# Count products of the top-k search: other waits, another place, one pass, and a loop over heads written out

## What was changed

The count product (`totals`) moves from the second quarter of the gate tile to the end of the first. It waits for the previous head's values to be evacuated from the bank, no longer for `prob_lo`. Its operands become fp32r copies (`sample_ones`, `counts`) instead of float32 ones. VectorE reads the sums (`read_totals`) before it makes `prob_lo`, and copies each count to `counts`. `values` no longer waits for the next count. TensorE's loop over heads 1 to 15 becomes straight-line code. The last head's transposes are issued three quarters into the first tail tile. The rounds that list the chosen keys are spread over four tail tiles from the second on, not three. The first tile after the sample attention does the products of the high weights first, and waits for each part of its input in them.

```diff
+    counts = at("counts", A0 + 768 + 4 * 472, [P, 4], F32R)
...
+    sample_ones = at("sample_ones", TAIL + 3232, [P, P], F32R)
...
-            v.tensor_reduce(count3, over[:], AX.X, ALU.add).then_inc(S("count_ready"), 1)
+            step(v.tensor_reduce(count3, over[:], AX.X, ALU.add))
+            v.tensor_copy(counts[:, 0:3], count3).then_inc(S("count_ready"), 1)
+
+        def read_totals(hp1):
+            dve.wait_ge(S("total_ready"), hp1)
+            step(v.tensor_scalar(reached, ps[:, 3, 0:3], float(TOPK_S), None, ALU.is_ge))
 
         def first_bits():
-            step(v.tensor_scalar(reached, ps[:, 3, 0:3], float(TOPK_S), None, ALU.is_ge))
...
         def two_bits(n):
-            step(v.tensor_scalar(reached, ps[:, 3, 0:3], float(TOPK_S), None, ALU.is_ge))
...
             kv = h // 4
+            if not first:
+                read_totals(h)
...
             if first:
                 dve.wait_ge(S("tables_landed"), 14 * 16)
+                v.tensor_copy(counts[:], wiq[:, 0:4])
+                step(v.tensor_copy(sample_ones[:], same_sample))
                 count_over(first_candidates)
             else:
                 prob_low(h)
-                dve.wait_ge(S("total_ready"), h)
...
         def count_at_bound():
-            dve.wait_ge(S("total_ready"), HEADS)
+            read_totals(HEADS)
...
             if n == 2:
                 chosen_codes()
+                chosen_rounds(range(0, 3))
             if n == 3:
-                chosen_rounds(range(0, 5))
+                chosen_rounds(range(3, 8))
                 first_places()
             if n == 4:
-                chosen_rounds(range(5, 11))
+                chosen_rounds(range(8, 13))
             if n == 5:
-                chosen_rounds(range(11, LIST // 8))
+                chosen_rounds(range(13, LIST // 8))
...
             if hi_first:
                 pe.wait_ge(hi_ready[p], q + p)
                 for k in range(KT):
+                    if parts is not None:
+                        pe.wait_ge(parts, k + 1)
...
         def totals(hp1):
-            pe.wait_ge(S("pt_dve"), hp1)
+            if hp1 > 1:
+                pe.wait_ge(S("attn_evac"), hp1 - 1)
             pe.wait_ge(S("count_ready"), hp1)
-            mm(ps[:, 3, 0:3], same_sample, count3, start=True, stop=True).then_inc(S("total_ready"), 1)
+            mm(ps[:, 3, 0:4], sample_ones[:], counts[:], start=True, stop=True).then_inc(S("total_ready"), 1)
 
         tile(Q_C, 1, N_C)
         logits(0)
-        with pe.Fori(1, HEADS) as h:
+        for h in range(1, HEADS):
             tile(Q_C + h, 0, N_C + h)
             transpose_prob(h)
-            tile(Q_C + h, 1, N_C + h, between=lambda part: totals(h) if part == 1 else None)
-            pe.wait_ge(S("count_ready"), h + 1)
+            tile(Q_C + h, 1, N_C + h, between=lambda part: totals(h) if part == 0 else None)
             values(h)
             logits(h)
-        tile(*tail_tile(0), N_D)
-        transpose_prob(HEADS)
+        tile(*tail_tile(0), N_D, between=lambda part: transpose_prob(HEADS) if part == 2 else None)
         values(HEADS)
...
-        tile(Q_F2, 0, N_F2, parts=S("att_split"))
+        tile(Q_F2, 0, N_F2, parts=S("att_split"), hi_first=True)
```

More of the change, by code:

```diff
@@ L1681, in body_c @@
                 evac(h - 1, h)
-        chain.enter(0, 0, 6)
+        chain.enter(0, 0, 8)
         body_c(0, first=True)
         chain.leave(1)
-        chain.enter(0, 0, 14)
+        chain.enter(0, 0, 15)
         body_c(1, second=True)
@@ L1689, in _ @@
         with dve.Fori(2, HEADS) as h:
-            chain.enter(h, 2, 12)
+            chain.enter(h, 2, 13)
             body_c(h)
```

## What the kernel has to compute

```python
def _indexer_topk(qi, wi, ki, q_pos, topk):
    s = jnp.einsum('bqhd,bsd->bqhs', qi, ki, preferred_element_type=jnp.float32)
    score = jnp.einsum('bqh,bqhs->bqs', wi.astype(jnp.float32), jax.nn.relu(s))
    k_pos = jnp.arange(ki.shape[1], dtype=jnp.int32)
    causal = k_pos[None, :] <= q_pos[:, None]
    score = jnp.where(causal[None], score, -jnp.inf)
    _, idx = lax.top_k(score, topk)
    valid = idx <= q_pos[None, :, None]
    return idx, valid

def _gathered_attention(q, k_sel, v_sel, valid):
    ...
    p = jax.nn.softmax(logits, axis=-1).astype(v_sel.dtype)
    o = jnp.einsum('btngj,btjnd->btngd', p, v_sel)
    return o.reshape(b, t, ATT_WIDTH)

# in _project_in: z = h @ w_in, with h (520, 2048) and w_in (2048, 13456)
```

## The kernel as it stood

| | |
|---|---|
| time, median of 3 runs | 1953.98 us (1951.19 to 1958.31) |
| the profiled execution: its time / its span | 1951.91 us / 1950.1 us |
| TensorE busy | 1873.0 us, 96% |
| VectorE busy | 1074.3 us, 55% |
| GpSimd busy | 770.3 us, 40% |
| ScalarE busy | 609.6 us, 31% |
| mean granted TensorE clock | 0.992 |
| chain that ended last | TensorE 83%, VectorE 11%, issue 2% |
| DMA for instructions (q8) | 81 packets, 1.33 MB |

### Its profile

The page is one execution under the profiler, slowest core; times in us unless marked ns, Lnnn a source line. Parts: engine busy times, 40 slices in busy tenths (PEclk is TensorE's granted clock), DMA queues, the critical chain, the costliest instruction groups (busy, mean ns, idle before and its releaser), DMA issues.

```text
span 1950.1 us, 34530 instructions
## 1 busy us (share of the span) xinstructions
PE 1873.0 (96%) x14209; PEld 1746.6 (90%) x14209; DVE 1074.3 (55%) x1786; ACT 609.6 (31%) x831; POOL 770.3 (40%) x656
## 2 busy tenths in 40 slices
PE   7999999999999999989899898999999999999997
PEld 5779999999999998989899898999999999987775
DVE  4468878775888566455555545458414211153333
ACT  4344444443333343323232232311213211132223
POOL 2220000004555655444454444434767443444442
PEclk9999999999999999999999999999999999999999
DMA  9983453545444445232222323243486666544333
GB/s 343 374 274 104 116 156 115 147 120 141 108 108 108 125 138 165 65 97 75 70 75 70 90 55 97 65 139 94 139 272 222 212 200 197 152 133 151 108 108 131
DMA packets 335256, 275.91 MB, mean 141 GB/s; under 512 B 10211, under 2 KB 276895, under 8 KB 333823
## 3 DMA queue, kind: packets, MB, share of 16 engines
q1 hardware_dynamic: 320447, 242.51, 41.7%
q0 software_dynamic: 5632, 16.78, 2.5%
q10 hardware_dynamic: 9072, 15.10, 2.4%
HBM read 252.56 MB, written 22.26 MB: 141 GB/s over the span
## 4 chain that ended last, share of the span: by engine, by line
PE 83%; DVE 11%; issue 2%; DMA 1%; ACT 1%; POOL 1%; DVEq 0%; SPq 0%; ACTq 0%; POOLq 0%
PE acc L2055 45%; PE ps L2621 9%; PE ps L2105 7%; PE acc L2105 7%; PE ps L2068 1%; PE acc L2039 1%; PE ps L2375 1%; DVE qiT L1358 1%; PE ps L2250 1%; PE ps L2391 1%; DVE q_lo L1362 1%; DVE q_hi L1361 1%; POOL wlo L693 1%; PE acc L2612 1%; PE ps L2561 1%
## 5 line engine op out<-in xcount | busy, mean ns | idle before, releaser
L693 POOL TENSOR_TENSOR wlo<-raw,whi 128x512 fp32r<-128x512 f32 (+1 forms) x492 | 632.3, 1316 | 895.0 <-ACT whi L824 894.7
L2055 PE MATMUL acc<-act_hi,whi 128*128 128x260 f32 (+1 forms) x2560 | 561.5, 294 | 5.9 <-DVE act_lo L1296 2.5
L2055 PE MATMUL acc<-act_hi,wlo 128*128 128x260 f32 (+1 forms) x2560 | 548.7, 289 | 0.0
L2055 PE MATMUL acc<-act_lo,whi 128*128 128x260 f32 (+1 forms) x2560 | 548.5, 289 | 0.0
L824 ACT CAST whi<-raw 128x2048 fp32r<-128x2048 f32 (+1 forms) x123 | 221.2, 1798 | 772.7 <-PE acc L2055 587.3
L2055 PEld LDWEIGHTS acc<-act_hi,whi 128*128 128x128 f32 x2560 | 406.7, 190 | 23.2 <-issue 16.2
L2055 PEld LDWEIGHTS acc<-act_lo,whi 128*128 128x128 f32 x2560 | 405.4, 190 | 0.7
L2055 PEld LDWEIGHTS acc<-act_hi,wlo 128*128 128x128 f32 x2560 | 404.4, 190 | 0.0
L1376 DVE TENSOR_TENSOR op_lo<-raw,op_hi 128x1024 fp32r<-128x1024 f32 x90 | 109.7, 1221 | 38.9 <-ACT op_hi L933 38.9
L933 ACT CAST op_hi<-raw 128x1024 fp32r<-128x1024 f32 x90 | 94.2, 1051 | 111.1 <-PE ps L2105 37.2
L2621 PE MATMUL ps<-whi,act_hi 128*128 128x512 f32 x256 | 101.7, 397 | 0.0
(11 more groups left out here) (402 smaller groups left out, 3322.2 us busy)
## 6 DMA issues: line engine op xcount, KB each, us to landing
raw<-in_w_in SPq DMA_DIRECT2D x75, 1024.0 KB, 5.8
ring<-in_w_ada SPq DMA_DIRECT2D x32, 1024.0 KB, 10.4
raw<-in_w_in SPq DMA_DIRECT2D x60, 512.0 KB, 4.6
raw<-in_w_a_proj SPq DMA_DIRECT2D x16, 1024.0 KB, 10.1
gate_unit<-in_w_ada SPq DMA_DIRECT2D x16, 1024.0 KB, 7.0
raw<-in_w_out SPq DMA_DIRECT2D x16, 1024.0 KB, 5.1
big<-mb_dram SPq DMA_DIRECT2D x8, 1040.0 KB, 9.6
raw<-in_w_b_proj SPq DMA_DIRECT2D x16, 512.0 KB, 4.1
```

The costliest lines, as they stand in the source:

```text
L693: return nc.gpsimd.tensor_tensor(wlo[p][:, a:b], raw[p][:, a:b], whi[p][:, a:b].bitcast(F32), ALU.subtract)
L2055: last = mm(o, w, x[:, k, s], start=(k == 0 and n == 0), stop=(k == kt - 1 and n == 2))
```

## A guess before measuring

The prediction took TensorE, busy 96% of the span, to bound the kernel. Savings of 39.2 + 3.9 + 4 = 47 us, less 1 to 2 us for new pooling-stage stops, took 1953.98 us to 1908 us, range 1899 to 1919.

## Measured

The kernel now needs 3.0% less time.

| | before | after |
|---|---|---|
| time, median | 1953.8 us (1951.19 to 1958.31, 4 runs) | 1896.36 us (1895.16 to 1898.51, 4 runs) |
| ratio to before | | 0.9697, 95% interval 0.9681 to 0.9713 |
| span of the profiled execution | 1950.1 us | 1893.6 us |
| TensorE busy | 1873.0 us, 96% | 1857.1 us, 98% |
| mean granted TensorE clock | 0.992 | 0.998 |

The kernel became 57 us faster.

The account below looks back on a forecast made before the run.

Parts of the forecast that it names:

- The 39.2 us go, and nothing takes their place: Heads, 15 loop turns: TensorE's waits for prob_lo, 39.2 us in all, vanish; VectorE and the weights cause no new wait.
- A stop in the heads costs its idle time and nothing more: Heads: removing the 15 stops was counted as 39.2 us of waiting, with nothing added for the clock behind them.
- One pass saves 3.9 us: Heads, count product: one pass takes about 0.12 us instead of 0.38 us in two, saving 0.26 x 15 = 3.9 us.
- The loop written out costs little: TensorE's head loop: fetching some 3,000 more instructions was given little weight, as straight-line stages show no such stops.
- the rival of 1960 us: Heads: fetching the written-out loop stalls TensorE about 3.5 us per head, giving 1960 us; given little, slower 0.02.
- The transposes a quarter tile earlier remove about 4 us: After the last head: earlier transposes remove most of the 3.1 us idle before values and of values' slowness, about 4 us.
- 1 to 2 us lost in the pooling stage: Pooling stage: new small stops cost 1 to 2 us, since VectorE's work is only shifted.

## Review

### Why the prediction was right in its direction and too small

**The main cause.** TensorE stood still once in each of 15 turns, waiting for VectorE's `prob_lo`, though the count product needed only a free bank and a count made one head earlier. With nothing but that wait taken away, and the place of the product, VectorE's order of reading and the wait of values for the next count changed with it, the kernel went from 1953.5 us to 1900.9 us. Putting these four back in the changed kernel cost 47 us (1896.4 to 1943.6 us). They were not tried singly, but in the trace of before only the wait for `prob_lo` stops TensorE in the heads. In the traces the 15 turns went from 469.8 to 417.6 us, and that is 52.2 of the 56.5 us of the whole.

**"The 39.2 us go, and nothing takes their place": right.** The row of these waits is gone, TensorE is busy in 417.6 of the 417.6 us, and the engines that were said to have room had it. Neither values nor logits waits for anything in the turns.

**A stop in the heads costs its idle time and nothing more: the step that failed.** The prediction took for the heads 39.2 us of waits and 3.9 us for the second pass of the float32 count product, 43.1 us in all; 52.2 us came. It put what the clock does behind a stop at nothing in the heads. The pieces, from one traced execution of each kernel:

| piece of the heads | predicted | measured |
|---|---|---|
| idle time, 15 x 2.6 us | 39.2 | 39.2 |
| stretches at half clock behind 5 of the stops: 36.6 us for half tiles that take 5 x 5.83 us otherwise | 0 | 7.5 |
| second pass of the count product | 3.9 | 1.6 |
| slow start behind a stop, taken as the rest, 0.26 us a turn | 0 | 3.9 |

The 0.26 us a turn agree with 0.24 us where the stop was put back and 0.23 us where a stop of 1.5 us was put in. They lie in the first product behind the stop: the float32 count product took 0.38 us of the chain there and 0.12 us in an unbroken stream, the one-pass form 0.24 us and at most 0.01 us. What TensorE does in that time no run shows. The prediction read the 0.38 us as the price of two passes, so its 3.9 us held this cost under another name; one error nearly made up for the other, by luck, and the net miss in these two rows is 1.6 us.

The half clock is the larger miss, and it could have been seen: the granted clock of the stage was 0.98, and the values of the last head, behind the last stop, took 2.90 us where those of another head took 1.57 us. The prediction counted that for this one stop and not for the fifteen before it. The 7.5 us are those of one execution, of 1951.91 us. In 17 further ones of the kernel before, the time follows the mean granted clock: 1949.5 to 1951.5 us in the five at 0.992 to 0.994, 1956.5 to 1960.2 us in the nine at 0.986 to 0.989. So the half clock costs most executions more than that. That the stops are its cause is shown by three kernels. With the stop back, stretches of 3.4 us at 1.2 GHz, half of the 2.4 GHz of all other turns, stood behind three of the 15 stops, one of them 6.8 us long. With stops of 1.5 us there were none in the heads. With the long delay kept but filled with useless products there were none either, and the 15 turns took 462.0 us instead of 466.7 us. The Trainium skill, page "TensorE: Matmul & The Clock Gate", section "What's actually happening", has the array's clock at 1.2 GHz when the engine has been idle and at 2.4 GHz when it has been busy; these traces agree in that granted clocks of 0.50 stand behind stops and 1.00 in an unbroken stream, but behind most of the stops of 2.6 us the clock stayed at 1.00.

**"One pass saves 3.9 us": too much.** With the two-pass float32 product back, in the new place, the kernel took 1898.8 us against 1896.4 us, and the heads 1.6 us more.

**"The loop written out costs little": right.** With the loop put back the heads took 417.5 against 417.6 us, so the rival of 1960 us, in which fetching the written-out instructions stalls TensorE, had nothing to it here. Behind the heads the kernel with the loop was some 2 us faster in its trace, in part by a shorter wait for `wlo` (1.0 against 3.2 us); that the loop is the cause is not shown.

**"The transposes a quarter tile earlier remove about 4 us": right.** The stretch after the last head went from 29.7 to 25.7 us, the stop before values from 3.1 to 0.2 us.

**"1 to 2 us lost in the pooling stage": wrong, but the new spread of the rounds gained nothing either.** The stage became 1.7 us shorter, from 150.6 to 148.9 us. The stop of 2.2 us before its transposes of the state became 0.4 us, a new one of 1.2 us came, and eight products took 1.99 us in place of 3.26 us at half clock. Their row before:
```profile
1371.13 3.26 PE ps L2438 x8
```
In the kernel before with the new wait in the heads, which kept the old rounds and the stop of 2.2 us, these products took 1.99 us too and the stage 149.0 us. So the 1.7 us are for the most part the half clock that did not come there, and not the spread. The new order of products in the first tile after the sample attention was not tried alone: TensorE waits there for `wlo`, 2.2 us in two stops before and 3.2 us in one after, so no gain shows.

### What to carry to other kernels

Read from the waits what a product needs, not what its wait asks for: one small product, in the stream of a busy TensorE, that waits for the end of another engine's work stops everything behind it. In a kernel like this one, price a stop of TensorE as its idle time plus about a quarter of a microsecond plus a share of what the clock does after it, and look at the granted clock of the stage before summing: 0.98 over 470 us was worth 7.5 us here. Where such a stop can't go, making it shorter can pay more than its length: with the 15 stops cut from 2.6 to 1.5 us the time went from 1943.6 to 1921.9 us, 21.7 us for 17.9 us of idle time.

### What the runs showed of the hardware

- The half clock came behind some stops only: five of 15 stops of 2.6 us in one execution, three of 15 in another kernel with the same stop, none of 15 stops of 1.5 us, and none where the delay was filled with products. Behind a single stop of about 3 us at the end of the sample attention it came in three traces (2.9, 3.0 and 3.1 us) and not in two others, that of after (3.2 us) among them (3.1 us in the other). Behind the stop of 2.2 us in the pooling stage it came in one of two traces. What decides between equal stops stays open.
- Each such stretch lasted 3.4 us, once 6.8 us, and began between 0.5 us before and 1.7 us after the restart. In the heads, the 48 products behind it took 7.3 to 7.4 us, or 8.6 us behind the long one, where they take 5.8 to 5.9 us.
- A float32 product of 3 columns took 0.38 to 0.39 us of the chain behind a stop (0.51 and 0.52 us in two turns with a half clock) and 0.12 us in the stream; a fp32r one of 4 columns took 0.24 us (0.27 to 0.34 us in the turns with a half clock) and at most 0.01 us.
